# Query jobs divided at token 256, and half of the first query weights loaded and split by itself

## What was changed

Query jobs were two halves of 288 tokens for each 128 query columns; now they are tokens 0 to 255 and 256 to 575. The first query chunk `q0` comes in two loads of 128 columns each; the first is issued when token tile 0 has landed, and is split by itself. TensorE's order becomes: turn tiles 0 and 1, job (0, 0), turn 2, job (1, 0), turn 3 and 4, jobs (2, 0) and (3, 0), the decay projections, decay jobs 0 and 1, the four second query jobs, decay jobs 2 and 3. ScalarE, VectorE and the weight queue get sequences to match; `turned` is divided in two (`turned`, `turned_rest`), and `sums` into `sums` and `squares`. Three places in the ring of high parts are reassigned. The diff, cut to its core:

```diff
+Q0 = 256
+Q_COLS = [(0, Q0), (Q0, TQ - Q0)]
 def job_order():
-    for i in range(TILES):
-        o += [(("hT", i, 0), "A"), (("hT", i, 1), "V")]
-        if i == 2:
-            o.append((("q", 0, 0), "A"))
-    o += [(("q", t, x), "A") for t, x in ((1, 0), (0, 1), (1, 1))]
+    o += turned(0) + turned(1) + queries([(0, 0)]) + turned(2) + queries([(1, 0)]) + turned(3) + turned(4)
+    o += queries([(2, 0), (3, 0)])
     o += [(("ga", x), "V") for x in range(2)]
     for g in (0, 1):
         o += [(("la", g, x), "A") for x in range(2)]
-    o += [(("q", t, x), "A") for t in (2, 3) for x in range(2)]
+    o += queries([(t, 1) for t in range(4)])
...
+        def first_queries():
+
+            lo, hi = (ring_r[:, PLACE[0], :], ring_r[:, PLACE[RING + 1], :])
+            return [ap.rearrange("p (k n) -> p k n", n=256)[:, :, 0:P] for ap in (chunk("q0").rearrange("p k n -> p (k n)"), lo, hi)]
...
                 if c == 0:
+                    sp.wait_ge(x_in[0], 16)
+                    sp.dma_start(chunk("q0")[:, :, 0:P], A["w_q"].rearrange("(k p) n -> p k n", p=P)[:, :, 0:P])\
+                      .then_inc(q_in, 16)
                     sp.wait_ge(x_in[2], 16)
-                if c == 2:
+                if c == 1:
                     wait_inputs(sp)
...
-            std(0, 0)
-            sums(1)
-            std(0, 2)
+            sums(1)
+            std(0, 0)
+            squares(1)
+            act.wait_ge(q_in, 16)
+            src, _, dst = first_queries()
+            act.activation(dst, src, ACT.Copy).then_inc(q_high, 1)
...
-                if k >= 2:
-                    wait_full(act, dict(LAST_USE)[CHUNKS[k - 2]])
-                src, _, dst = flat(n)
+                if k >= 3:
+                    wait_full(act, dict(LAST_USE)["q0" if n == "kv" else CHUNKS[k - 2]])
+                src, _, dst = flat(n) if k else second_queries()
...
             turned(0)
+            turned(1)
+            turned_rest(0)
+            turned_rest(1)
+            sums(3)
+            std(0, 2)
+            squares(3)
             high("q0")
-            turned(1)
-            sums(3)
+            std(0, 4)
+            drain_q(0, 0)
             turned(2)
-            std(0, 4)
+            turned_rest(2)
             high("ga")
-            drain_q(0, 0)
-            turned(3)
-            turned(4)
-            for t, x in ((1, 0), (0, 1), (1, 1)):
-                drain_q(t, x)
             high("q1")
+            drain_q(1, 0)
+            for i in (3, 4):
+                turned(i)
+                turned_rest(i)
+            drain_q(2, 0)
+            drain_q(3, 0)
...
             turned(0)
+            dve.wait_ge(q_high, 1)
+            src, dst, high = first_queries()
+            dve.tensor_tensor(dst, src, high, ALU.subtract).then_inc(q_split, 1)
             turned(1)
-            turned(2)
-            low("q0")
+            turned_rest(0)
+            turned_rest(1)
+            measured(2)
+            normalise(0, h, 2, ROWS_ALL[2]).then_inc(xn_ready, 1)
             measured(4)
             centred(3).then_inc(xn_ready, 1)
+            low("q0")
             normalise(0, h, 4, ROWS_ALL[4]).then_inc(xn_ready, 1)
-            turned(3)
-            turned(4)
+            turned(2)
+            turned_rest(2)
             low("ga")
+            low("q1")
+            for i in (3, 4):
+                turned(i)
+                turned_rest(i)
...
-            for i in range(3):
-                turn(i)
+            turn(0)
+            turn(1)
+            pe.wait_ge(q_split, 1)
+            wait_turned(2)
+            query_job(0, 0)
+            turn(2)
             wait_split(pe, "q0")
-            pe.wait_ge(h_split, 3)
-            pe.wait_ge(h_split2, 3)
-            query_job(0, 0)
+            query_job(1, 0)
             turn(3)
             turn(4)
-            query_job(1, 0)
-            pe.wait_ge(h_split, 5)
-            pe.wait_ge(h_split2, 5)
-            query_job(0, 1)
-            query_job(1, 1)
-            wait_split(pe, "ga")
+            wait_split(pe, "q1")
+            query_job(2, 0)
+            query_job(3, 0)
+            wait_turned(5)
```

More of the change, by code:

```diff
@@ L87, in job_order, with turned, queries @@
     o = []
-    for i in range(TILES):
-        o += [(("hT", i, 0), "A"), (("hT", i, 1), "V")]
-        if i == 2:
-            o.append((("q", 0, 0), "A"))
-    o += [(("q", t, x), "A") for t, x in ((1, 0), (0, 1), (1, 1))]
+    def turned(i):
+        return [(("hT", i, 0), "A"), (("hT", i, 1), "V")]
+    def queries(jobs):
+        return [(("q", t, x), "A") for t, x in jobs]
+    o += turned(0) + turned(1) + queries([(0, 0)]) + turned(2) + queries([(1, 0)]) + turned(3) + turned(4)
+    o += queries([(2, 0), (3, 0)])
     o += [(("ga", x), "V") for x in range(2)]
@@ L355, in decoder_kernel @@
         wrt_in = sem("wrt_in")
+        q_in, q_high, q_split = sem("q_in"), sem("q_high"), sem("q_split")
         x_in = [sem(f"x_in{i}") for i in range(TILES)]
@@ L457, in chunk_parts @@
             if n[0] == "q":
-                return place, [(place, A["w_q"].rearrange("(k p) n -> p k n", p=P)[:, :, x:x + 256])]
+                src = A["w_q"].rearrange("(k p) n -> p k n", p=P)[:, :, x:x + 256]
+                return place, [(place, src)] if x else [(place[:, :, P:], src[:, :, P:])]
             if n == "ga":
@@ L480, in flat @@
             w = KC * RANK if n == "ga" else 4 * 256 if n[:3] == "brA" else SLOT
-            c, high = PLACE[CHUNKS.index(n) % RING], PLACE[RING + CHUNKS.index(n) % 2]
+            c, high = PLACE[CHUNKS.index(n) % RING], PLACE[RING + (1 if n == "q0" else CHUNKS.index(n) % 2)]
+            if n == "ga":
+                return ring[:, c, 0:w], ring_r[:, c, 0:w], ring_r[:, c, w:2 * w]
             return ring[:, c, 0:w], ring_r[:, c, 0:w], ring_r[:, high, 0:w]
@@ L488, in parts, with second_queries @@
             return [ap.rearrange("p (k n) -> p k n", n=w) for ap in (high, low)]
+        def first_queries():
+            lo, hi = (ring_r[:, PLACE[0], :], ring_r[:, PLACE[RING + 1], :])
+            return [ap.rearrange("p (k n) -> p k n", n=256)[:, :, 0:P] for ap in (chunk("q0").rearrange("p k n -> p (k n)"), lo, hi)]
+        def second_queries():
+            return [ap.rearrange("p (k n) -> p k n", n=256)[:, :, P:] for ap in flat("q0")]
         def wait_split(eng, n):
@@ L769, in sums, with squares @@
                 link(act.activation(mv[0:r, i, 0:1], mv[0:r, i, 1:2], ACT.Copy, scale=-1.0 / D))
+            def squares(i):
+                r = ROWS_ALL[i]
                 link(act.activation(gq_flat[0:r, 0:D], h[0:r, i, :], ACT.Square, bias=mv[0:r, i, 0:1],
@@ L799, in turned, with turned_rest @@
                 act.activation(hT_hi[:, 0:4, cols], hx[:, 0:4, cols], ACT.Copy).then_inc(h_hi, 1)
+            def turned_rest(i):
+                cols = slice(i * P, i * P + ROWS_ALL[i])
                 wait_job(act, ("hT", i, 1))
@@ L805, in drain_q @@
                 if x == 0:
-                    drain(key, qT[:, t, 0:HQ], bank(key)[:, 0:HQ], scale=HD ** -0.5)
+                    drain(key, qT[:, t, 0:Q0], bank(key)[:, 0:Q0], scale=HD ** -0.5)
                 else:
                     wait_full(act, key)
-                    act.activation(qT[:, t, HQ:SEQ], bank(key)[:, 0:SEQ - HQ], ACT.Copy, scale=HD ** -0.5)
+                    act.activation(qT[:, t, Q0:SEQ], bank(key)[:, 0:SEQ - Q0], ACT.Copy, scale=HD ** -0.5)
                     act.activation(qs[:, :, t * T_S:t * T_S + T_S],
-                                   bank(key)[:, SEQ - HQ:HQ].rearrange("p (b t) -> p b t", t=T_S), ACT.Copy,
+                                   bank(key)[:, SEQ - Q0:TQ - Q0].rearrange("p (b t) -> p b t", t=T_S), ACT.Copy,
                                    scale=HD ** -0.5).then_inc(act_drained, 1)
             turned(0)
+            turned(1)
[4 more added lines that the diff above has]
+            squares(3)
             high("q0")
-            turned(1)
-            sums(3)
+            std(0, 4)
+            drain_q(0, 0)
             turned(2)
-            std(0, 4)
+            turned_rest(2)
             high("ga")
-            drain_q(0, 0)
-            turned(3)
-            turned(4)
-            for t, x in ((1, 0), (0, 1), (1, 1)):
-                drain_q(t, x)
-            high("q1")
+            high("q1")
+            drain_q(1, 0)
[4 more added lines that the diff above has]
+            drain_q(3, 0)
             def exps(g):
@@ L857, in _ @@
             logs((0, 1))
+            drain_q(0, 1)
+            drain_q(1, 1)
             high("kv")
-            for x in range(2):
-                drain_q(2, x)
+            drain_q(2, 1)
+            drain_q(3, 1)
             exps(0)
             exps(1)
-            for x in range(2):
-                drain_q(3, x)
             logs((2, 3))
@@ L1112, in _ @@
             normalise(0, h, 0, ROWS_ALL[0]).then_inc(xn_ready, 1)
-            measured(2)
             centred(1).then_inc(xn_ready, 1)
```

(47 more changed lines are left out.)

## What the kernel has to compute

```
h = layer_norm(concat([meta, x]), ln_emb_g, ln_emb_b)
z = h @ w_in       # [q 512 | k 128 | v 128 | gq 512 | gk 512 | gv 1024 | ga 16 | gr 1024 | gates 2048]
log_a = log_sigmoid(ga @ w_alpha2 + b_alpha) / 16
# then: sliding-window attention on q, k, v; gated linear attention on gq, gk, gv, log_a;
# both merged through the gates, a LayerNorm, a mixture of 32 experts, and a LayerNorm
```

## Baseline

| what | value |
|---|---|
| median of 3 runs | 955.76 us |
| the profiled execution's own time | 955.62 us |
| its span in the trace | 952.9 us |
| TensorE matmul busy | 826.7 us (87%) |
| VectorE busy | 407.4 us (43%) |
| ScalarE busy | 274.8 us (29%) |
| chain that ended last, by engine | PE 68%, DMA 12%, DVE 9%, SP queue 7%, ACT 3% |

### Profiler output for the unedited kernel

The page is one execution under the profiler, slowest core; times in us unless marked ns, Lnnn a source line. Parts: engine busy times, 40 slices in busy tenths (PEclk is TensorE's granted clock), DMA queues, the critical chain, the costliest instruction groups (busy, mean ns, idle before and its releaser), DMA issues.

```text
span 952.9 us, 12647 instructions
## 1 busy us (share of the span) xinstructions
PE 826.7 (87%) x5254; PEld 636.2 (67%) x5254; DVE 407.4 (43%) x785; ACT 274.8 (29%) x530; POOL 73.8 (8%) x96
## 2 busy tenths in 40 slices
PE   2799999998999999999999989984999697786850
PEld 1789999885788878899999988774433232332320
DVE  4456644569625555732314166556122111111118
ACT  6367112335324345522122242120211011011113
POOL 1200300000000000000000010001011100101010
PEclk8899999999699999999999999995899998899875
DMA  9221533101114342222222064167999999999726
GB/s 322 95 90 60 188 122 94 45 13 33 45 50 125 109 133 72 86 70 89 67 89 79 33 251 161 41 239 315 397 417 418 421 417 418 421 419 420 303 94 238
DMA packets 65367, 178.70 MB, mean 188 GB/s; under 512 B 7168, under 2 KB 41184, under 8 KB 52880
## 3 DMA queue, kind: packets, MB, share of 16 engines
q1 hardware_dynamic: 53792, 144.45, 40.3%
q0 software_dynamic: 10832, 31.04, 9.3%
q10 hardware_dynamic: 688, 2.43, 0.7%
HBM read 165.33 MB, written 21.36 MB: 196 GB/s over the span
## 4 chain that ended last, share of the span: by engine, by line
PE 68%; DMA 12%; DVE 9%; SPq 7%; ACT 3%; issue 1%; ACTq 0%; POOLq 0%; DVEq 0%
PE bank L1658 16%; PE bank L1660 15%; PE bank L1659 15%; DMA wgu<-in_w_exp_up 10%; PE bank L2030 7%; SPq L554 6%; PE bank L2052 2%; PE bank L1866 1%; SPq L558 1%; PE bank L1766 1%; DVE ring L1121 1%; PE bank L1886 1%; PE bank L1895 1%; PE bank L1962 1%; PE bank L1879 1%
## 5 line engine op out<-in xcount | busy, mean ns | idle before, releaser
L1658 PE MATMUL bank<-hT,ring 128*128 128x288 f32 (+2 forms) x608 | 184.0, 303 | 15.5 <-DVE ring L1121 13.5
L1660 PE MATMUL bank<-hT,ring 128*128 128x288 f32 (+2 forms) x608 | 181.4, 298 | 0.0
L2030 PE MATMUL bank<-wgu,XT 128*64 128x512 f32 x512 | 131.0, 670 | 39.5 <-DMA wgu<-in_w_exp_up 37.8
L1658 PEld LDWEIGHTS bank<-hT,ring 128*128 128x128 f32 (+1 forms) x608 | 114.8, 189 | 21.8 <-DVE ring L1121 14.2
L2030 PEld LDWEIGHTS bank<-wgu,XT 128*64 128x64 f32 x512 | 44.4, 154 | 124.2 <-issue 117.6
L1660 PEld LDWEIGHTS bank<-hT,ring 128*128 128x128 f32 (+1 forms) x608 | 114.6, 189 | 0.6
L1121 DVE TENSOR_TENSOR ring<-ring,ring 128x2048 fp32r<-128x2048 f32 (+2 forms) x32 | 68.0, 2126 | 96.7 <-ACT ring L787 96.6
L787 ACT ACTIVATE ring<-ring 128x2048 fp32r<-128x2048 f32 (+2 forms) x32 | 56.1, 1752 | 112.9 <-PE bank L1660 112.2
L1590 DVE TENSOR_TENSOR act<-bank,sil 128x256 f32<-128x256 f32 x16 | 6.8, 424 | 159.4 <-PE bank L2038 143.3
L1659 PE MATMUL bank<-hlo_r,ring 128*128 128x288 f32 x240 | 70.7, 295 | 0.0
L1659 PE MATMUL bank<-osb,ring 128*128 128x288 f32 (+2 forms) x224 | 68.2, 304 | 0.0
(11 more groups left out here) (351 smaller groups left out, 1485.6 us busy)
## 6 DMA issues: line engine op xcount, KB each, us to landing
wgu<-in_w_exp_gate SPq DMA_DIRECT2D x32, 1024.0 KB, 22.9
wgu<-in_w_exp_up SPq DMA_DIRECT2D x32, 1024.0 KB, 25.1
wd<-in_w_exp_down SPq DMA_DIRECT2D x32, 1024.0 KB, 27.0
ring<-in_w_in SPq DMA_DIRECT2D x17, 1024.0 KB, 5.2
ring<-in_w_in SPq DMA_DIRECT2D x8, 512.0 KB, 4.6
s<-in_state_gla POOLq DMA_DIRECT2D x4, 1024.0 KB, 6.1
out<-s POOLq DMA_DIRECT2D x4, 1024.0 KB, 5.1
ring<-in_w_gla_br SPq DMA_DIRECT2D x4, 1024.0 KB, 5.3
```

The lines of the kernel that those rows point to most:

```text
L1658: pe.matmul(out, sh, mh, start=first, stop=False)
L1660: return pe.matmul(out, sl, mh, start=False, stop=last)
L2030: ins = pe.matmul(bk[t, :].rearrange("p (h f) -> p h f", h=2), XT[:, kc, t], wgu[n][a][:, :, kc, :], start=(kc == 0), stop=(kc == KC - 1))
```

## Forecast, written ahead of the run

The prediction took TensorE at the kernel's head to be bound by its operands. Query jobs left, 58.6 us at 39.44 us before against 50.5 us at 36.3 us after, gave 8 us saved: 948.0 us, range 944.5 to 953.0 us.

## Measured

Change in run time: -0.67%.

The changed kernel takes 947.37 us, the median of 6 runs (945.65 to 949.82); beside it the kernel before took 954.12 us (6 runs, 951.87 to 956.06). The ratio is 0.9933, 95% interval 0.9918 to 0.9948, so the change takes 6.4 us off (954.12 x 0.0067). The span of the profiled execution is 944.7 us.

A forecast was written before the change was run, and what follows sets the result against it.

The forecast's parts named there:

- The sign: Whole kernel: faster by over 0.3% given 0.83, within 0.3% 0.11, slower by over 0.3% 0.06.
- the cause: Head of the kernel: the first job needs only tiles 0 and 1 and half the chunk, so starts ten us earlier.
- the landing of the half chunk: Head of the kernel: the first half of the first query weight chunk lands near 10 us.
- the forecast's sum: Query jobs left: six of 3.19 us at 39.44 us before, four of 3.54 us at 36.3 us after; 8 us saved.
- What bounds the head: Head of the kernel: TensorE is bound by its operands, waiting 13.5 us before the first query product at 28.14 us.
- The start of the first product: First query job: starts near 18.5 us, ten earlier than before.
- the path behind the landing: Before the first product: half of a 1.91 us copy, two tiles' 1.49 us drains and high copies, two 1.27 us GpSimd splits.
- The low clock in the first job: First query job: its 24 products again run at the low clock.
- the new pauses: Second and third query jobs: waits for the chunk's other half and the second query chunk; some 2 us idle there.
- the key/value split: Key/value chunk: its split waits for a later query job, but ended some 4 us before its first product; no new wait.
- The case for a slower kernel: Early jobs at half clock plus a key/value wait of several microseconds: about 959 us; slower by over 0.3% given 0.06.

## Afterwards

### Why the prediction was right, and which terms were off

The forecast was 948.0 us and the measurement 947.37 us. The sign and the cause held: the first query job needs fewer tokens and weights, so TensorE starts sooner. That the number came so close is in part luck. One term, the landing of the half chunk, was too early by 2.8 us, and with the measured start the forecast's sum gives 4.7 us in place of 8. A gain at the first key job, which the forecast did not have, made up for part of that. And the forecast took its 8 us off the 955.76 us of three runs, while six runs of the kernel before have a median of 954.12 us: 7.8 us were forecast and 6.4 measured.

*What bounds the head.* The forecast said that TensorE waits there for its operands and that an earlier first product reaches the end, since TensorE and then the expert stream follow it. That held: in single traces the first query product moved from 28.14 to 21.28 us and the first expert matmul from 669.41 to 664.00 us. The main cause of the gain is that the first query job needs two token tiles in place of three and that the other first jobs fill the time in which the later tiles are made ready. With this division and order, and the first weight chunk loaded and split whole (its load issued when the first tile has landed), the kernel was 4.3 us faster than before (ratio 0.9955, 95% interval 0.9940 to 0.9970), some two thirds of the change's 6.4 us (0.9933). With the half chunk alone in the old order it was 2.1 us faster (0.9978, 0.9963 to 0.9993); the two add up to the whole within these intervals.

*The start of the first product.* This is the term that was off: the forecast let the half chunk land near 10 us, for which it named no row, and so had the first product at 18.5 us. The half's high copy could start only at 12.85 us, the product at 21.28 us. From landing to product 8.4 us passed, where the forecast had 8.5, so the path behind the landing was read rightly and the landing alone was wrong by 2.8 us. Three runs confirm it. With the whole chunk loaded in one piece the copy started 1.48 us later and took 0.85 us longer, and the product came 2.32 us later. With ScalarE's table load taken out of the way, tile 0 was ready sooner and the product stayed at 21.29 us. With the load issued 3.73 us sooner, the copy started at 13.50 and the product at 21.92 us, both some 0.65 us later than in the changed kernel. The forecast had left out that the token tiles still fill the DMA engines then: from 6 to 9 us, with the half's load issued at 5.38 us, the tiles moved 1.17 MB and not one packet of the half moved. The Trainium skill, page "DMA: Bandwidth & Descriptors", section "Queues, rings and completion order", says that each engine goes round the queues it has work for, packet by packet. With the early issue the trace fits this: both queues moved in 6 to 9 us (365 of the profile's packets of the weights and 271 of the tiles), and since the tiles' packets are larger, the half got 0.19 of 1.18 MB. In the changed kernel the trace does not show it, and why the half got no turn at all in these 3 us stays open.

*The low clock in the first job, the new pauses, the key/value split.* The forecast had the 24 products of the first job at the low clock. They did run slowly up to 25.88 us: 20 intervals of 0.213 us from 21.63 us on, against 0.118 us in the second job. It had some 2 us idle ahead of the third job: 2.40 us. It had no new wait for the key/value chunk, whose split now waits for a later query job: the first key product follows the last decay job at 67.06 us without a wait. The case for a slower kernel, half clock throughout the early jobs and a new wait there, didn't come about.

*The sum.* The forecast counted the query jobs left at one point of time in both orders. Four jobs of the new order were to be done at 36.3 us and were at 39.73 us, mostly by the late landing. With four jobs of 3.54 us left there, and six of 3.19 us at 39.44 us before, the forecast's own sum gives 4.7 us in place of 8, and the traces show 4.82 us at the first key product. The next gain in these traces was not forecast: in the kernel before, TensorE ran the first key job mostly at half clock, 18 products in 3.82 us after the second pair of decay jobs; in the changed kernel at full clock, 25 in 3.34 us. The lead rose there by 1.54 us, most of it by this stretch, and fell again to 5.41 us at the first expert matmul. The low stretch is in the profiles of both kernels with the old division (granted 0.55 in the kernel before, and in it with the half alone) and in none of the four with the new one (1.00 in each). Whether it goes with the division is not shown by six executions: the mean granted clock varies between runs of one kernel (0.922 to 0.935 in 14 runs of the kernel before, 0.927 to 0.931 in six of the changed one), and both profiled executions of the old division are low ones (0.923).

*What the clock blurs.* The same first product doesn't give the same lead. With only ScalarE's square root moved, the first product stood at 21.29 us as in the changed kernel, but the third job opened at half clock (13 products in 2.55 us at a granted 0.50), and the third gq drain came at 97.86 us in place of 95.90 us, though the medians of the two agree. The Trainium skill, page "TensorE: Matmul & The Clock Gate", section "What's actually happening", says that the number of slow matmuls differs from run to run of one kernel. These two traces are of two kernels and can't show that, but the 14 runs of the kernel before are in line with it: their mean granted clocks lie between 0.922 and 0.935. So a lead of 1 or 2 us in one trace is within what the clock alone moves, and the 4.3 and 2.1 us above rest on the ratios; the 1.54 us rests on one trace of each kernel.

### What to carry to other kernels

Where a first product waits, ask how few tokens and weights it needs, and give the tile that isn't ready yet to later jobs: here the division at a tile's edge, with the order that goes with it, brought about 4.3 us and the half load about 2.1. A load's landing is not its issue plus the time it takes alone: look at what the DMA engines carry in between, since 3.73 us of earlier issue brought the first weights no sooner here. And when an early lead is counted, count jobs left at one point of time in both orders, and then look at the clock behind every pause of TensorE.

### What the runs showed that was not expected

- ScalarE's function order alone made a table load: with the sums (Copy) first, a second load of 1.28 us stands at 8.23 us, and with the square root first only the one at 4.31 us. The Trainium skill, "ScalarE: Activation LUTs", section "What ACT_TABLE_LOAD costs", gives about 1283 ns for one load, and the trace agrees.
- The low part of half a chunk took VectorE 2.30 us while GpSimd split a tile beside it (23.04 to 24.31 us, the half alone in the old order), and 1.22 us in the changed kernel, where GpSimd was idle then. The split of a whole chunk in the kernel before shows the same step: 3.37 us beside GpSimd (from 24.71 us), and 2.29 us alone (from 65.27 us). So the new order also takes a split of weights out of GpSimd's way.
- The clock column can mislead early on. The changed kernel's window over the first query job has 1.00 there (third figure from the end), but the starts of its products, in the timeline of TensorE, lie 0.21 us apart for 256 columns, against 0.118 us in the second job. Per column that is the pace of the first job of the kernel before (0.24 us for 288 columns), where the clock column has 0.50 from 24 to 30 us:

```profile
21.28:26.24 4.96, 4.96 (x24) 4.96 (x25) 4.78 (x10) 2.10 (x5) 0.00 (x0) 1.00 1.01 384
```

```profile
21.63 0.41 PE L1708 MATMUL bank<-osb,ring 128*128 128x256 f32 x1
...
21.84 0.41 PE L1709 MATMUL bank<-hT,ring 128*128 128x256 f32 x1
...
22.06 0.41 PE L1707 MATMUL bank<-hT,ring 128*128 128x256 f32 x1
```
